# Four weight units in flight from the FFN on, and the last three pairs in pieces of one k tile

## The diff under test

SyncE, before it issues unit u from the first unit of F0 on, waits until unit u - 4 has landed. The last six units (three pairs) are issued in pieces of one k tile, 256 KB each, the two sides in turn. Each piece has a semaphore of its own, and TensorE waits for each before its matmul. In the first of the three pairs piece j of both sides waits for one of the four units ahead; in the other two it waits for piece j of both sides of the pair before. The order of the units, their places and the arithmetic stay.

```diff
--- before.py
+++ after.py
@@ -126,6 +126,10 @@
         _last.pop(_p)
 
 
+FLIGHT = 4
+SPLIT = len(UNITS) - 6
+
+
 BANKS = ("side3", "acc0", "acc1", "turn0", "turn1", "side0", "side1", "side2")
 TILES = ((1, 0), (2, 0), (3, 0), (0, 0), (0, 1), (1, 1), (2, 1), (3, 1))
 
@@ -260,7 +264,8 @@
 
 
         raw_here = [sem(f"raw_here{i}") for i in range(len(PLACES))]
-        last_here = [[sem(f"last_here{e}_{j}") for j in range(1, UK)] for e in range(2)]
+        part_here = [[[sem(f"part_here{n}_{e}_{j}") for j in range(UK)] for e in range(2)]
+                     for n in range((len(UNITS) - SPLIT) // 2)]
         x_here = [sem(f"x_here{g}") for g in range(len(GROUPS))]
         w_here = [sem(f"w_here{g}") for g in range(len(GROUPS))]
         w_here0 = sem("w_here0_second")
@@ -369,16 +374,25 @@
 
                     sp.wait_ge(mrg_ready, 2)
                 unit = weights[name][i]
-                if u < len(UNITS) - 2:
+                if u < SPLIT:
+                    if u >= INDEX["F0", 0, 0]:
+
+                        sp.wait_ge(*arrived(u - FLIGHT))
                     sp.dma_start(ring[p][:, :], unit).then_inc(raw_here[p], 16)
-                elif u == len(UNITS) - 1:
-
+                elif (u - SPLIT) % 2:
+
+                    n = (u - SPLIT) // 2
                     before = weights[name][weight_unit(*UNITS[u - 1])[1]]
                     for j in range(UK):
                         part = slice(NB * j, NB * j + NB)
-                        sp.dma_start(ring[PLACE[u - 1]][:, part], before[:, part]
-                                     ).then_inc(last_here[0][j - 1] if j else raw_here[PLACE[u - 1]], 16)
-                        sp.dma_start(ring[p][:, part], unit[:, part]).then_inc(last_here[1][j - 1] if j else raw_here[p], 16)
+                        if n == 0:
+
+                            sp.wait_ge(*arrived(SPLIT - FLIGHT + j))
+                        else:
+                            for e in range(2):
+                                sp.wait_ge(part_here[n - 1][e][j], 16)
+                        sp.dma_start(ring[PLACE[u - 1]][:, part], before[:, part]).then_inc(part_here[n][0][j], 16)
+                        sp.dma_start(ring[p][:, part], unit[:, part]).then_inc(part_here[n][1][j], 16)
 
             for g, (k0, n, _, _) in enumerate(GROUPS):
                 if k0 >= 12:
@@ -972,12 +986,13 @@
                 for i in range(i0, i1):
                     us = [INDEX[job, i, e] for e in range(2)]
                     for u in us:
-                        pe.wait_ge(*arrived(u))
+                        if u < SPLIT:
+                            pe.wait_ge(*arrived(u))
                     for j in range(UK):
                         k = UK * i + j
                         for e, u in enumerate(us):
-                            if us[1] == len(UNITS) - 1 and j:
-                                pe.wait_ge(last_here[e][j - 1], 16)
+                            if u >= SPLIT:
+                                pe.wait_ge(part_here[(u - SPLIT) // 2][e][j], 16)
                             rows = slice(64 * e, 64 * e + 64)
                             ins = mm(acc[nb % 2][rows, :], still[job[0]][:, k, :], k_tiles(ring[PLACE[u]], NB)[:, j, :],
                                      start=k == 0, stop=k == kt - 1)
```

## The computation

```python
h = rms_norm(x, norm1_g)
proj = h @ w_in                                  # 2048 x 6400
gate_a, gate_b = sigmoid(proj[..., GA]), sigmoid(proj[..., GB])
y_a = s5_mixer(proj[..., U], ..., w_glu, b_glu)  # state space, 1024 wide
y_b = sink_window_attention(q, k, v, sinks)      # 16 heads of 64, window 128
x = x + (gate_a * (y_a @ w_a) + gate_b * (y_b @ w_b)) @ w_o
h2 = rms_norm(x, norm2_g)
x = x + (silu(h2 @ w_gate) * (h2 @ w_up)) @ w_down   # d_ff 5632
out = rms_norm(x, normf_g)
```

## Where the time went without the edit

| | |
|---|---|
| time, median of 3 runs | 732.51 us (731.21 to 734.73) |
| the profiled execution, its own time | 736.85 us |
| its span, slowest core (core 3) | 735.1 us; the eight cores 726.8 to 735.1 us |
| TensorE busy | 584.9 us, 80% |
| DMA | 236.62 MB, mean 322 GB/s |
| chain that ended last | DMA 50%, TensorE 33%, VectorE 13% |

### Profiler output for the unedited kernel

One profiled execution on the slowest core, in us unless ns is written; L12 is line 12 of the kernel. 1 busy time (PEld: TensorE's weight loads), 2 busy tenths in 40 slices (PEclk: granted clock), 3 DMA queues, 4 the chain that ended last, 5 costly groups with the idle time before them and its releaser, 6 DMA issues.

```text
span 735.1 us, 7262 instructions; the slowest of 8 cores (726.8 to 735.1 us)
## 1 busy us (share of the span) xinstructions
PE 584.9 (80%) x2999; PEld 267.7 (36%) x2999; DVE 200.3 (27%) x415; ACT 107.0 (15%) x191; POOL 22.9 (3%) x35
## 2 busy tenths in 40 slices
PE   9999999999969488998986676666676675757575
PEld 7788846635424222332222222222222222212122
DVE  4987411599999511010000000000000000000002
ACT  5554431333130000010100000000000000000001
POOL 0000002042010000000000000000000000000000
PEclk9999999999988678888879999999999999999999
DMA  8999989999999999999999999999999999999981
GB/s 218 292 267 348 332 292 323 338 340 338 341 331 341 335 326 340 344 341 342 331 343 340 346 341 333 340 341 338 342 331 340 340 346 342 323 343 342 341 258 45
DMA packets 45328, 236.62 MB, mean 322 GB/s; under 512 B 6480, under 2 KB 15824, under 8 KB 18544
## 3 DMA queue, kind: packets, MB, share of 16 engines
q1 hardware_dynamic: 44224, 233.85, 95.0%
q10 hardware_dynamic: 864, 1.72, 0.8%
q0 software_dynamic: 208, 0.59, 0.4%
HBM read 235.56 MB, written 0.52 MB: 321 GB/s over the span
## 4 chain that ended last, share of the span: by engine, by line
DMA 50%; PE 33%; DVE 13%; SPq 1%; issue 1%; ACT 1%; DVEq 0%
DMA ring<-w_U 29%; DMA ring<-w_d 19%; PE acc L982 19%; PE side L918 5%; DVE tmp L145 3%; PE turn L918 3%; PE acc L918 3%; DVE own L146 2%; DMA w_raw<-w_u 2%; DVE own L148 2%; PE turn L1141 1%; PE side L1074 1%; DVE power L329 1%; DVE b_tmp L330 1%; PE side L1060 1%
## 5 line engine op out<-in xcount | busy, mean ns | idle before, releaser
L982 PE MATMUL acc<-ring,xg 128*64 128x512 f32 x1024 | 254.4, 644 | 73.7 <-DMA ring<-w_U 73.1
L982 PEld LDWEIGHTS acc<-ring,xg 128*64 128x64 f32 x1024 | 81.8, 146 | 227.6 <-issue 226.4
L982 PE MATMUL acc<-ring,m_t 128*64 128x512 f32 x352 | 88.3, 647 | 42.0 <-DMA ring<-w_d 40.5
L886 DVE SCALAR_TENSOR_TENSOR s_c<-s_b,turn 128x256 f32<-128x256 f32 x11 | 4.6, 421 | 237.4 <-ACT s_b L607 237.4
L982 PEld LDWEIGHTS acc<-ring,m_t 128*64 128x64 f32 x352 | 29.8, 147 | 99.2 <-issue 97.5
L891 DVE TENSOR_TENSOR x<-x,turn 128x512 f32<-128x512 f32 x2 | 1.4, 688 | 129.5 <-PE turn L1141 129.5
L982 PE MATMUL acc<-ring,mrg 128*64 128x512 f32 x128 | 34.1, 700 | 1.5 <-DVE mrg L876 1.5
L530 ACT ACTIVATE g_sb<-acc 128x512 f32<-128x512 f32 x9 | 5.4, 595 | 189.8 <-PE acc L982 189.8
L530 ACT ACTIVATE g_sb<-acc,col 128x512 f32<-128x512 f32 x11 | 7.6, 687 | 172.4 <-PE acc L982 170.9
L658 DVE TENSOR_TENSOR w_low<-w_raw,wk_hi 128x1024 fp32r<-128x1024 f32 x16 | 19.6, 1226 | 18.5 <-ACT wk_hi L481 16.4
L918 PE MATMUL side<-wk_hi,xk_hi 128*128 128x512 f32 x64 | 20.2, 392 | 0.6 <-ACT wk_hi L481 0.5
(11 more groups left out here) (203 smaller groups left out, 526.7 us busy)
## 6 DMA issues: line engine op xcount, KB each, us to landing
ring<-w_G SPq DMA_DIRECT2D x44, 1024.0 KB, 33.6
ring<-w_U SPq DMA_DIRECT2D x44, 1024.0 KB, 34.1
ring<-w_d SPq DMA_DIRECT2D x42, 1024.0 KB, 34.0
ring<-w_g SPq DMA_DIRECT2D x32, 1024.0 KB, 12.2
ring<-w_o SPq DMA_DIRECT2D x16, 1024.0 KB, 24.8
ring<-w_q SPq DMA_DIRECT2D x8, 1024.0 KB, 19.3
ring<-w_b SPq DMA_DIRECT2D x8, 1024.0 KB, 17.9
ring<-w_a SPq DMA_DIRECT2D x8, 1024.0 KB, 19.0
```

Source lines behind the costliest of these rows:

```text
L982: ins = mm(acc[nb % 2][rows, :], still[job[0]][:, k, :], k_tiles(ring[PLACE[u]], NB)[:, j, :], start=k == 0, stop=k == kt - 1)
```

## Expected

The weight stream was taken to set the time: 713.7 + 1.2 + 0.45 + 9.5 = 724.85 us against 735.1, 10.2 less. From 732.5 that gives 722.3; with 3 us taken back, 725.3 us, range 718 to 733.

## Timing with the edit

Run time stayed within half a per cent, up by 0.46%.

The kernel takes 736.87 us (median of 10 runs) against 733.13 us of the kernel before, run beside it. The ratio is 1.0046, 95% interval 1.0032 to 1.006: slower by 3.4 us by the ratio, and 11.6 us above the forecast.

The account below looks back on a forecast made before the run.

Parts of the forecast that it names:

- 4 MB more in 2 KB rows cost 1.2 us: End of the weight stream: 4 MB more in 2 KB rows move at about 308 GB/s, not 341, costing about 1.2 us.
- Even engines end at 713.7 us: Stream behind 705 us: busy shares packed together make 8.7 us, so even DMA engines would be done at about 713.7 us.
- The doubt that a straggler might have a fixed rate: End of the stream: if each DMA engine has its own fixed rate, a straggler ends unchanged; gain 0 to 2 us.
- 7.10 us of matmuls behind the last landing shrink to 0.45: Behind the last landing: 32 matmuls in one piece, 7.10 us, become two matmuls, some 0.45 us.
- Four units are too few: From F0 on: four units can't cover issue and landing, share falls 1.00 to 0.97, 744 us; slower in all 0.10.
- The 9.5 us of norm and store: Kernel end, behind the last matmuls: norm and store take 9.5 us, which the change doesn't touch.

## Looking back

### Why the prediction was wrong

I forecast 725.3 us, 7.2 us less than the kernel before; it became 3.4 us slower. The change does two things: it limits the weight units of 1 MB in flight to four from the FFN on, and it cuts the last three pairs of units into pieces of one k tile, 256 KB each. The pieces cost time where little was forecast, and the limit gained little where much was.

**The main cause of the measured outcome is the address pattern of the pieces.** The change brings the last 6.3 MB in 24 pieces that each read every fourth 2 KB of a 1 MB unit. In the profile after, the stream from 700 to 720 us runs at 140 to 218 GB/s with the DMA engines busy (share 0.80 to 1.07), where the rest runs at 339. With the same pieces, waits and row size, but each piece in one block of device memory, the kernel took 745.8 us, ratio 0.999 to the kernel before; the change as it is took 749.1 us, ratio 1.0068 (the kernel before takes 747.1 and 744.6 us on these two chips; the intervals, 0.9972 to 1.0008 and 1.0047 to 1.0089, lie apart). On the chip of the contiguous pieces, the strided pieces alone, without the limit in the FFN, took 752.1 us, ratio 1.0053 (1.0023 to 1.0083), and the limit alone 745.1 us, ratio 0.998. The DMA engines stood idle as long with contiguous pieces as with strided ones (2.7 and 2.8 us each between 700 us and the last row, means over the cores), and the rows took 103 and 125 ns: the rows are slow, the queue isn't empty. Contiguous pieces took the loss away and no more; why the forecast gain is missing stands below.

The Trainium skill, page "DMA: Bandwidth & Descriptors", section "Latency and other measured facts", tells of copies between tensors in HBM that fall below the full 214 GB/s when the rows of a tile lie a large power of two apart (207 GB/s at 512 KiB, 103 at 4 MiB), calls channel aliasing an inference that is not verified, and advises to pad the pitch by a few KiB or "lay tiles out contiguously". Our pitch of 8 KB is far smaller, and the measurement goes the same way: 125 ns a row with the pitch, 103 without. Why the pattern is slow was not measured here.

**"4 MB more in 2 KB rows cost 1.2 us": the step that failed.** I read the rate of 2 KB rows, 308 GB/s, from a stretch in which the kernel before still mixed them with 8 KB rows, and I took it for a cost of the row's size. For contiguous pieces it was about right: 192 rows on each engine at 103 ns against 96 are 1.3 us. Strided they took 130 ns, 6.5 us in all, 5.6 us more than the 64 rows of the kernel before.

**"Even engines end at 713.7 us": half right, and the gain far too large.** I added up the DMA share behind 705 us on the slowest core (713.9 us with the last stretch, a share of 0.04, which I left out). From the last row of that core, at 723.0 us, it promised 9.3 us. The limit evens the engines: their landings of one unit stood 11.8 us apart on the mean of the cores and 17.9 us on the slowest, and 5.5 us after. The doubt that a straggler might have a fixed rate falls too: the spread of the slowest core grew from 9 us (250 to 300 us) to 18 us (640 to 690 us), with the change it stayed at 5 to 6 us in the FFN, and the total was 339 GB/s in both; engines held back to a straggler of fixed rate would have moved less. But the limit alone gave 0.16% (-0.1 to 0.4%), about 1.2 us where 9 were forecast. I read the gain from the end of the most uneven core: from 700 us to the last row its engines stood idle 9.1 us each, but on the mean of the eight cores it was only 4.9 us, and after the change 1.8 us. Part of that was taken back at the entry, where the limit begins and the engines already stood 4 to 9 us apart: core 0 lost 0.8 MB (332 GB/s against 341 for 90 us), 2.4 us; the mean of the cores is 0.3 MB. At 700 us core 0 had 5.6 MB still to come, 4.4 MB before, and it became the slowest core. On the chip where the limit ran alone no trace of the kernel before was taken. The kernel with the pieces alone is the same up to its last three pairs, and there the landings on the two slowest cores stood 12.8 us apart, not 18, so less was to be gained; how the rest went stays open.

**"7.10 us of matmuls behind the last landing shrink to 0.45": mis-sized.** The 32 matmuls followed the landing of a whole unit at 718.33 us, but the last pieces were still coming in beside them; the kernel before has this row:

```profile
720.00:725.00 5.00, 5.00 (x26) 1.89 (x22) 0.00 (x0) 0.00 (x0) 0.00 (x0) 1.00 0.04 16
```

Its last 2 KB row begins at 723.0 us and TensorE ends at 725.6 us, so 2.6 us stood behind the stream, not 7.1. After, the last row begins at 725.65 us and the matmuls end at 727.33 us, 1.7 us and not 0.45; a matmul of the kernel is two instructions in the trace (352 for the 176 matmuls of the down product), so the two behind the last piece are four, 0.9 us at 7.10 us for 32. TensorE's part of the change was worth 1 us.

**"Four units are too few" (the way to slower at 744 us): did not happen.** The body stayed at share 1.00. The kernel became slower by the strided rows, a way that I had not considered. The 9.5 us of norm and store stayed (727.3 to 736.8 us).

### What to carry to other kernels

When a transfer is cut into pieces so that compute can start earlier, cut it along the address order of device memory, or lay the data out anew: a piece of strided rows can cost more than the wait it saves. Even in one block each, the pieces gained nothing that could be measured here (ratio 0.999, 0.9972 to 1.0008). Look at GB/s beside the DMA share; a share near 1 at half the rate means slow transfers, not an empty queue. A bound on what is in flight evens out uneven DMA engines, but where they have drifted apart already it collects part of the same time at its start; no run here set the bound earlier. Read such a gain from the mean of the cores too, not from the most uneven one alone.

### What the runs showed of the hardware that I had not expected

- The 16 DMA engines of a core drift apart in one long stream: the landings of one unit spread over 4 to 9 us between 250 and 300 us and over 9 to 18 us between 640 and 690 us, in cores whose total rate is the same. With four units in flight the spread from 640 to 690 us is 5.0 to 6.3 us.
- Four 1 MB units in flight held 339 to 341 GB/s on each of eight cores, as some 11 did (34 us at 340 GB/s); the time from issue to landing fell from 34 to 12.2 us.
- Two thirds of the 8 KB rows take 309 ns also in the full stream, the others longer, 385 ns on the mean. When engines run dry at the end of the kernel before, nearly all that are left take 309 ns: a straggler does speed up, from some 385 to 309 ns, a fifth.
- A 2 KB row took 103 to 105 ns in contiguous pieces and 110 to 130 ns in strided ones. In the view of tiles, issuing one strided piece of the change held SyncE up to 3.3 us (core 5), one of the same kernel with contiguous pieces up to 1.7 us (core 5).
- The Trainium skill, page "DMA: Bandwidth & Descriptors", section "Bandwidth", has the rule to batch transfers to at least 1 MiB for 75% of the peak. Here the 1 MB units moved 339 GB/s; with contiguous pieces of 256 KB the four 5 us stretches of core 0 from 700 us on moved 250, 237, 305 and 350 GB/s, with shares of 0.78, 0.89, 1.01 and 1.00. So with several in flight they can reach the same rate; on the mean of the four, 286 GB/s, they did not, and no run separates their size from the waits between them.
